# Gate products of the second block's merge computed inside the attention units

**Trace summary.** One profiled execution on the slowest core, in us unless ns is written; L12 is line 12 of the kernel. 1 busy time (PEld: TensorE's weight loads), 2 busy tenths in 40 slices (PEclk: granted clock), 3 DMA queues, 4 the chain that ended last, 5 costly groups with the idle time before them and its releaser, 6 DMA issues.

```text
span 3546.0 us, 57639 instructions
## 1 busy us (share of the span) xinstructions
PE 3172.2 (89%) x22992; PEld 2354.9 (66%) x22992; DVE 1638.5 (46%) x2555; ACT 1364.2 (38%) x1780; POOL 800.8 (23%) x487
## 2 busy tenths in 40 slices
PE   7999999969976999999999899996777699599996
PEld 5887666644434887688752687775776487388885
DVE  2110155555997333211011512345766521489996
ACT  4442245553334322344212321224332232278884
POOL 4444200000004444344420222102222234200001
PEclk9999999989998999999999997557999899799998
DMA  2222511101211222222246121000000033399996
GB/s 104 95 95 89 219 54 47 47 24 64 75 62 36 95 92 87 77 95 95 88 169 219 54 66 66 24 0 11 4 4 4 2 101 102 119 388 412 412 411 271
DMA packets 106923, 397.17 MB, mean 112 GB/s; under 512 B 11680, under 2 KB 11696, under 8 KB 106240
## 3 DMA queue, kind: packets, MB, share of 16 engines
q1 hardware_dynamic: 95040, 347.42, 27.3%
q0 software_dynamic: 8400, 35.15, 2.6%
q10 hardware_dynamic: 3312, 12.06, 0.8%
HBM read 361.55 MB, written 33.03 MB: 111 GB/s over the span
## 4 chain that ended last, share of the span: by engine, by line
PE 78%; DVE 11%; issue 6%; ACT 3%; DMA 1%; POOL 1%; DVEq 1%; ACTq 0%; SPq 0%; POOLq 0%
PE psum L222 13%; PE psum L220 13%; PE psum L221 13%; PE psum L1776 6%; PE psum L2611 4%; PE psum L2612 4%; PE psum L2613 4%; PE psum L526 3%; PE psum L1430 2%; PE psum L1113 2%; DVE mem L925 2%; PE psum L534 2%; PE psum L1410 2%; PE psum L794 1%; PE psum L557 1%
## 5 line engine op out<-in xcount | busy, mean ns | idle before, releaser
L210 POOL TENSOR_TENSOR ring_r<-ring,whi 128x1024 fp32r<-128x1024 f32 x247 | 602.3, 2448 | 1016.2 <-ACT whi L205 1016.2
L205 ACT ACTIVATE whi<-ring 128x1024 fp32r<-128x1024 f32 x247 | 255.6, 1054 | 527.5 <-DMA ring<-stream 527.3
L222 PE MATMUL psum<-xn_r,whi 128*128 128x512 f32 x1024 | 406.8, 397 | 0.0
L1776 PE MATMUL psum<-mem 64*64 64x64 f32 x9664 | 254.5, 227 | 83.9 <-issue 35.9
L2548 DVE TENSOR_TENSOR er_r<-er,eh 128x1024 fp32r<-128x1024 f32 x268 | 309.3, 1221 | 1.0 <-ACT eh L2536 0.6
L1776 PEld LDWEIGHTS psum<-mem 64*64 64x64 f32 x9664 | 234.1, 139 | 102.2 <-issue 56.2
L220 PE MATMUL psum<-ffn_xh,ring_r 128*128 128x512 f32 x704 | 280.1, 398 | 17.4 <-DVE xn_r L233 17.4
L2536 ACT ACTIVATE eh<-er 128x1024 fp32r<-128x1024 f32 x268 | 268.1, 1071 | 38.9 <-DMA er<-experts 38.6
L221 PE MATMUL psum<-ffn_xh,whi 128*128 128x512 f32 x704 | 281.6, 400 | 0.0
L794 PE MATMUL psum<-xn,ring 128*128 128x512 f32 x512 | 224.7, 599 | 8.5 <-DVE mem L732 4.3
L222 PEld LDWEIGHTS psum<-xn_r,whi 128*128 128x128 f32 x1024 | 194.2, 190 | 45.0
(11 more groups left out here) (510 smaller groups left out, 6086.7 us busy)
## 6 DMA issues: line engine op xcount, KB each, us to landing
ring<-stream SPq DMA_DIRECT2D x359, 512.0 KB, 3.5
er<-experts SPq DMA_DIRECT2D x276, 512.0 KB, 7.8
xs_dram<-zero_row POOLq DMA_DIRECT2D x1, 12288.0 KB, 40.3
xs<-xs_dram SPq DMA_DIRECT2D x23, 512.0 KB, 7.8
ys_dram<-y_t ACTq DMA_DIRECT2D x23, 512.0 KB, 6.7
mem<-rpb POOLq DMA_DIRECT2D x8, 512.0 KB, 4.5
resid<-x_t SPq DMA_DIRECT2D x1, 2048.0 KB, 7.6
spill<-resid POOLq DMA_DIRECT2D x1, 2048.0 KB, 10.7
```

Source lines behind the costliest of these rows:

```text
L205: act.activation(WHI.get(part, whi)[:, (SLAB_AT[part] + j) % RING, :, :], w, ACT.Copy).then_inc(w_hi, 1)
L210: pool.tensor_tensor(ring_r[:, s, :, :], ring[:, s, :, :], f(WHI.get(part, whi)[:, s, :, :]), ALU.subtract).then_inc(w_lo, 1)
L222: return pe.matmul(bank, hi[:, b, :], x_lo_, start=False, stop=stop, skip_group_check=True)
L1776: ins = pe.matmul(psum[o, bank, first:first + L], lhs(n)[r], rhs(n)[r], start=i == 0 if start is None else start, stop=i == len(terms) - 1 ...
```

**Old kernel.**

| | us |
|---|---|
| median of 3 runs (lowest, highest) | 3542.76 (3538.52, 3542.95) |
| the profiled execution's own time | 3547.57 |
| its span in the profile | 3546.0 |
| TensorE busy in it | 3172.2 (89%) |
| VectorE, ScalarE, GpSimd busy | 1638.5, 1364.2, 800.8 |
| mean granted TensorE clock | 0.923 |

**Reference program.**

```python
def branch_merge(gate_a, gate_b, y_a, y_b, proj_a, proj_b, w_out):
    merged = jax.nn.sigmoid(gate_a) * (y_a @ proj_a) + jax.nn.sigmoid(gate_b) * (y_b @ proj_b)
    return merged @ w_out
...
        h_x = modulate(rms_norm(x, norm1_g[l]), m_x[0], m_x[1])
        z_x = split_cols(h_x @ w_in[l])
...
        ya_c, ya_x = rwkv_mixer(z_c, z_x, ...)
        yb_c, yb_x = na_mixer(z_c, z_x, q_g[l], k_g[l], rpb[l], need_ctx=not last)
        x = x + m_x[2] * branch_merge(z_x[9], z_x[10], ya_x, yb_x, proj_a[l], proj_b[l], w_out[l])
```

**Modification.** The merge's 24 slabs become 16 of gates (`gates`) and 8 of projections (`proj`). The 16 gate slabs are used during attention: each unit gets four of a slab's eight `product`s, twelve matmuls, six ahead of its values and six behind. One gate tile is thus done in two units. ScalarE takes tanh of half of it, and the tile is stored in HBM; both sets are loaded again before the merge, which uses sigmoid(x) = (tanh(x/2) + 1) / 2 with the factor 1/2 moved into the split of the merged tile. The low input part stays in `xn` to the end of attention, and attention's scratch moves to `resid`.

```diff
-         ("merge2", 3 * DT), ("out2", DT)]
+         ("gates", 2 * DT), ("proj", DT), ("out2", DT)]
...
-        WHI = {"in2": whi2, "v2": whi2, "merge2": whi3, "out2": whi3}
+        WHI = {"in2": whi2, "v2": whi2, "gates": whi2, "proj": whi3, "out2": whi3}
...
-                    dve.tensor_tensor(resid_r[:, j, :], xn[:, j, :], f(xh2[:, j, :]), ALU.subtract).then_inc(x_lo, 1)
-
-            if n == 4:
-                dve.wait_ge(spilled, 16)
...
-                    ins = product(pe, psum[:, t % 2, :], w, k, xh2[:, k, :], resid_r[:, k, :], k == 0, k == DT - 1)
+                    ins = product(pe, psum[:, t % 2, :], w, k, xh2[:, k, :], xn_r[:, k, :], k == 0, k == DT - 1)
...
+            for n in range(3):
+                split_hi(act, "gates", n)
...
+        att = resid[:, :, :].rearrange("p a t -> p (a t)")
+        sc = att[:, 0:2 * TA].rearrange("p (b k) -> p b k", b=2)
+        pT = att[:, 2 * TA:4 * TA].rearrange("p (b k) -> p b k", b=2)
+        osb = att[:, 4 * TA:4 * TA + T].rearrange("p (q c) -> p q c", q=4)
+        stat = att[:, 4 * TA + T:4 * TA + T + 32].rearrange("p (s u) -> p s u", s=4)
+        tanh_sb = [shared[:, 11 * P + n * T:11 * P + (n + 1) * T] for n in range(2)]
+        GATES = 2 * DT
+        gate_tanh = sem("gate_tanh")
+        gate_stored = [sem(f"gate_stored{n}") for n in range(2)]
+        rb = [mem[:, at:at + 4 * T].rearrange("p (h j c) -> p h j c", h=2, j=16) for at in (65 * T, 20736)]
...
+            def store(n):
+                pool.wait_ge(gate_tanh, n + 1)
+                pool.dma_start(gates_dram[:, n, :], tanh_sb[n % 2]).then_inc(gate_stored[n % 2], 16)
+
+            pool.wait_ge(mask_in, 16)
+            biases(0)
+            for n in range(GATES):
+                split_lo(pool, "gates", n)
+                if n == 2:
+                    biases(1)
+                if n >= 4:
+                    store(n - 4)
+                if n == 8:
+                    biases(2)
+                if n == 12:
+                    biases(3)
+            for n in range(GATES - 4, GATES):
+                store(n)
...
-                if g:
+                if g % 8 == 1 and g > 8:
+                    pe.wait_ge(na_a.sem, na_a.at("y", pair(g) - 1))
+                elif g:
...
-                if p:
-                    pe.wait_ge(na_a.sem, na_a.at("y", p - 1))
                 for qt in range(4):
-                    ins = pe.transpose(psum[:, 7, qt * P:(qt + 1) * P], osb[:, qt, :], ident[:, :])
+                    ins = pe.transpose(psum[:, 4, qt * P:(qt + 1) * P], osb[:, qt, :], ident[:, :])
                 ins.then_inc(na_p.sem, 1)
+
+            def gate(g, part):
+                n, first = g // 2, 4 * (g % 2) + 2 * part
+                w = use_split(pe, "gates", n)
+                if n and first == 0:
+                    pe.wait_ge(gate_tanh, n)
+                for k in (first, first + 1):
+                    ins = product(pe, psum[:, 7, :], w, k, xh2[:, k, :], xn_r[:, k, :], k == 0, k == DT - 1)
+                if first == DT - 2:
+                    ins.then_inc(slab_used, 1)
...
                 turned_probs(g)
                 if g + 2 < UNITS:
                     scores(g + 2)
+                gate(g, 0)
+                values(g)
                 if g and g % 8 == 0:
                     turned_out(pair(g) - 1)
-                values(g)
+                gate(g, 1)
             turned_out(3)
...
+            def gate(n):
+                act.wait_ge(slab_used, SLAB_AT["gates"] + n + 1)
+                if n >= 2:
+                    act.wait_ge(gate_stored[n % 2], 16 * (n // 2))
+                act.activation(tanh_sb[n % 2], psum[:, 7, :], ACT.Tanh, scale=0.5).then_inc(gate_tanh, 1)
...
+                if g % 2:
+                    gate(g // 2)
+                elif g // 2 + 3 < GATES:
+                    split_hi(act, "gates", g // 2 + 3)
...
+            for n in range(2):
+                pool.wait_ge(gate_stored[n], 16 * DT)
+            pool.dma_start(xn[:, :, :], gates_dram[:, 1::2, :]).then_inc(gates_in[1], 16)
...
-                act.activation(xh3[:, j, :], xn[:, j, :], ACT.Copy).then_inc(m2x_act.sem, 1)
-                if j == 3:
-                    act.wait_ge(xd.sem, xd.at(0, "cen"))
-                    act.activation(ysq, yrows, ACT.Square).then_inc(s, 1)
             for q in range(4):
                 act.activation(ybh[:, q, :], yb[:, q, :], ACT.Copy).then_inc(m2x_act.sem, 1)
+            act.wait_ge(xd.sem, xd.at(0, "cen"))
+            act.activation(ysq, yrows, ACT.Square).then_inc(s, 1)
...
+            pool.dma_start(gate_a[:, :, :], gates_dram[:, 0::2, :]).then_inc(gates_in[0], 16)
...
-                pool.tensor_tensor(xn_r[:, j, :], xn[:, j, :], f(xh3[:, j, :]), ALU.subtract).then_inc(m2x_pool.sem, 1)
             for q in range(4):
                 pool.wait_ge(m2x_act.sem, m2x_act.at(0, f"b{q}"))
                 pool.tensor_tensor(ybl[:, q, :], yb[:, q, :], f(ybh[:, q, :]), ALU.subtract).then_inc(m2x_pool.sem, 1)
             for j in range(4):
-                split_lo(pool, "merge2", j)
+                split_lo(pool, "proj", j)
...
-                bank = 4 * (m % 2)
-                if m >= 2:
-                    pe.wait_ge(m2d.sem, m2d.at(m - 2, "b"))
-                for g in range(2):
-                    w = use_split(pe, "merge2", 3 * m + g)
-                    for k in range(DT):
-                        ins = product(pe, psum[:, bank + g, :], w, k, xh3[:, k, :], xn_r[:, k, :], k == 0, k == DT - 1)
-                    ins.then_inc(slab_used, 1)
-                w = use_split(pe, "merge2", 3 * m + 2)
+                bank = 2 * (m % 4)
+                if m >= 4:
+                    pe.wait_ge(m2d.sem, m2d.at(m - 4, "b"))
+                w = use_split(pe, "proj", m)
                 if m == 0:
                     pe.wait_ge(m2y_dve, 4)
-                for b, high, low in ((0, yah, yal), (1, ybh, ybl)):
+                for b, high, low in ((1, ybh, ybl), (0, yah, yal)):
                     for k in range(4):
-                        ins = product(pe, psum[:, bank + 2 + b, :], w, 4 * b + k, high[:, k, :], low[:, k, :], k == 0, k == 3)
+                        ins = product(pe, psum[:, bank + b, :], w, 4 * b + k, high[:, k, :], low[:, k, :], k == 0, k == 3)
...
+                act.activation(m2h[:, m, :], merged2[:, m, :], ACT.Copy, scale=0.5).then_inc(x_hi, 1)
...
-                    act.activation(gs[:, m % 2, g, :], psum[:, 4 * (m % 2) + g, :], ACT.Sigmoid).then_inc(m2a.sem, 1)
-                    next_slab(3 * m + 4 + g)
...
+                dve.scalar_tensor_tensor(m2l[:, m, :], merged2[:, m, :], 0.5, f(m2h[:, m, :]),
+                                         ALU.mult, ALU.subtract).then_inc(x_lo, 1)
...
+                    for b in range(2):
+                        dve.wait_ge(gates_in[b], 16)
+                dve.wait_ge(slab_used, SLAB_AT["proj"] + m + 1)
+                if m >= 2:
+                    dve.wait_ge(s, m2d.at(m - 2, "s"))
+                for b, tanh in enumerate((gate_a, xn)):
+                    dve.scalar_tensor_tensor(gs[:, m % 2, b, :], tanh[:, m, :], 1.0, psum[:, 2 * (m % 4) + b, :],
+                                             ALU.add, ALU.mult).then_inc(s, 1)
```

More of the change, by code:

```diff
@@ L63 @@
 for _n, _c in PARTS:
-    if _n in ("ffn1_in", "ffn1_out", "ffn2_in", "ffn2_out", "merge", "mix_out", "in2", "v2", "merge2", "out2"):
+    if _n in ("ffn1_in", "ffn1_out", "ffn2_in", "ffn2_out", "merge", "mix_out", "in2", "v2", "gates", "proj", "out2"):
         SPLIT_AT[_n] = _at
@@ L95, in end, with hybrid_block_kernel @@
         return len(self.value)
-def hybrid_block_kernel(nc, stream, par, x_t, vbias, gate_w, masks, ctx_t, rpb, router_w, lora, experts, spill, xs_dram, ys_dram, out):
+def hybrid_block_kernel(nc, stream, par, x_t, vbias, gate_w, masks, ctx_t, rpb, router_w, lora, experts, spill, gates_dram, xs_dram, ys_dram, out):
     ctx = ExitStack()
@@ L1168, in low @@
                     dve.wait_ge(x_hi, INPUT_AT["in2"] + j + 1)
-                    dve.tensor_tensor(resid_r[:, j, :], xn[:, j, :], f(xh2[:, j, :]), ALU.subtract).then_inc(x_lo, 1)
-            if n == 4:
-                dve.wait_ge(spilled, 16)
+                    dve.tensor_tensor(xn_r[:, j, :], xn[:, j, :], f(xh2[:, j, :]), ALU.subtract).then_inc(x_lo, 1)
             scaled(0)
@@ L1277, in block2_pe @@
                     at = slice(tt % 4 * P, tt % 4 * P + P)
-                    high, low = (xh2, resid_r) if tt < 4 else (hch, hcl)
+                    high, low = (xh2, xn_r) if tt < 4 else (hch, hcl)
                     for kk in range(2):
@@ L1370, in hybrid_block_kernel @@
         na_p = Order(sem("na_pe"), [("s", 0), ("s", 1)] + [m for g in range(UNITS) for m in
-                     [("t", g)] + ([("s", g + 2)] if g + 2 < UNITS else []) + ([("y", pair(g) - 1)] if g and g % 8 == 0 else []) + [("o", g)]]
```

(59 more changed lines are left out.)

**Estimate beforehand.** The prediction took TensorE to bound attention (at half clock) and the merge (at full clock). Gains of 90 + 8 + 2 us, less 7, gave about 93 us less: 3450 us, range 3432 to 3515 us.

**After the run.** The edit saved 2.4% of the run time.

The kernel after the change takes 3456.6 us (median of 4 runs, 3454.65 to 3459.76) against 3540.64 us of the kernel before in the same comparison (3537.9 to 3542.95): a ratio of 0.9757, 95% interval 0.9745 to 0.977, or 84.0 us less. The two profiled executions have spans of 3546.0 and 3453.3 us. That difference is 92.7 us.

What follows compares the result with a forecast made beforehand.

Steps and rivals of the forecast that it cites:

- The old work of a unit: Attention: a unit's work without the added matmuls, 6.88 us at half clock, expected to fall to about 3.5 us.
- Will the bursts lift the clock?: Attention: the gate bursts were expected to lift TensorE's clock from half to full and hold it for most of the stage.
- the other case (3616 us): Attention: bursts too thin to lift the clock, each unit 5.2 us longer, 165 us against 92 saved; slower 0.15.
- the cold case: Attention with TensorE still at half clock: an added matmul takes 0.43 us, twelve add 5.2 us a unit; slower 0.15.
- 16 slabs are worth 90 us: Merge: TensorE-bound at 5.65 us a slab, so taking 16 of 24 slabs off the path saves 90 us.
- A unit takes about 6.6 us on average, 8 us gained in attention: Attention: 3.5 us old work plus 2.8 us new, with waits about 6.6 us; 32 x 0.25 us gained, 8 us.
- 7 us lost to hand-overs and to first units at half clock: Deduction from the summed gains: 7 us for hand-overs and the first attention units at half clock.
- 2 or 3 us from the splits that went: Before the merge: without GpSimd and ScalarE splits of the normed input, a few VectorE operations may run 2 or 3 us quicker.
- The sum: Whole kernel: 90 + 8 + 2, less 7, gives about 93 us less, 3450 us.

**Why the prediction held, and where it missed.**

**The main cause.** The change takes 384 matmuls out of the merge, worth 88.4 us there at full clock (135.65 us to 47.2), and puts them into attention, where they cost nothing on balance, because they lift TensorE's granted clock in that stage from 0.50 (1.2 GHz) to 1.00 (2.4 GHz). The old work of a unit shrinks by more than the new work adds: 6.88 us before, 6.46 us with twelve matmuls more. Two runs show it from both sides. With the gate matmuls left out of the changed kernel and all else kept, the clock is 0.50, a unit without gate work takes 6.88 us, and the kernel takes 3477.61 us, 21 us longer than with them (3456.6; the attention stage alone is 22.6 us longer). With twelve matmuls per unit added to the kernel before, whose result nobody uses, it takes 3534.64 us against 3546.94, at a clock of 1.00 and 6.45 us a unit.

**Will the bursts lift the clock?** The prediction said yes, from two places in the old trace where dense matmuls had lifted it within some 5 us, and gave the other case (3616 us) a chance of 0.15. The clock was up inside the first unit. The old work of a unit, foreseen at 3.5 us at full clock, came to about 3.65 (6.46 less twelve matmuls of 0.235 us). The price that it gave the cold case, 0.43 us per matmul, was right as well: with six added matmuls per unit, the first units ran at half clock and took 9.55 us, 2.67 more than 6.88, or 0.44 us per matmul. The Trainium skill, page "TensorE: Matmul & The Clock Gate", section "What's actually happening", says that "the default state is throttled, and activity releases the throttle". This case's traces agree that work releases it, but not every kind did: before the change attention was busy 55.00 of 55 us by the profile's count and stood at 0.50 all the same; with matmuls of 128x128 by 512 columns added it stood at 1.00.

**16 slabs are worth 90 us.** The merge's matmuls measured 88.4 us less.

**A unit takes about 6.6 us on average, 8 us gained in attention.** A steady unit took 6.46 us, the first one 9.91; the stage went from 225.0 to 213.8 us and gained 11.2.

**7 us lost to hand-overs and to first units at half clock.** This term was mis-sized. The first unit cost 3.4 us (9.91 less 6.46), which the 11.2 above already hold. The merge's start cost 7.9 us by itself (a wait of 8.40 us against 0.52): with the gates gone, TensorE waits there for the last 8 us of VectorE and ScalarE steps on `ya`. So it was 11.3 us in all. With that wait moved behind the first twelve matmuls, the stretch from the end of RWKV to the output projection fell from 108.2 to 102.8 us, 5.4 less. The prediction counted hand-overs in general and did not follow what the gate products had covered.

**2 or 3 us from the splits that went.** This step failed: from the end of RWKV to TensorE's last matmul before the merge, 49.5 us became 49.9. Without the splits of the normed input, GpSimd runs less there, and some VectorE operations took less (the subtraction over 2048 columns 3.30 to 2.29 us, the first multiplications 1.4 to 0.6), but the splits of `yb` moved up into the place of those that went, and a VectorE operation of 32 columns, 0.22 us before, now takes 4.80 us while they run.

**The sum.** Forecast 93 us and 3450 us, measured 84.0 us and 3456.6 us. By the traces the two rewritten stages, attention and the stretch from the end of RWKV to the output projection, give 91.5 us: 11.2 in attention, 88.4 of merge matmuls, less 7.9 of waiting and 0.4 ahead of it, and 0.2 at the hand-over to the output projection. That this lies so near 93 is in part luck, as two misses offset each other: attention gave 11.2 us where 8 had been forecast, and the merge's side 80.3 where the other terms (90 and 2, less 7) make 85. Of what lies between 91.5 and 84.0, some 3 us are a longer last part of the kernel, of which up to 2 are matmuls of the output projection at half clock; the rest is within what the kernel before differs from one comparison to another (3540.64 to 3548.22 us), and no run assigns it.

**What to carry to other kernels.**

Look at the granted clock of each stage beside its busy share. Where TensorE paces a stage at 1.2 GHz, dense matmuls from a later stage may be taken in for nothing or less, as here, and the cheapest test is to add useless ones: six per unit made the kernel 53 us faster. Before moving work away from a place, ask which chain it was covering there, and put what doesn't need that chain first.

**What the runs showed of the hardware that was not expected.**

**Less is needed than the change used.** Bursts of three matmuls of 512 columns per half unit lifted the clock too, after three units (27 us, in one trace), and held it; bursts of six did it within 13 us of the first transposes in each of the four traces with twelve matmuls per unit. Once it was up, the stage went on at 1.00 with six matmuls per unit, and a unit took 5.06 us.

**A tiny VectorE operation can wait for a run of GpSimd operations.** The timeline of the kernel after:

```profile
2783.27 4.92 POOL L2354 TENSOR_TENSOR ybl<-mem,ybh 128x512 fp32r<-128x512 f32 x4
...
2783.43 4.80 DVE L2299 TENSOR_SCALAR mem<-mem 128x32 f32<-128x32 f32 x1
```

The 128x32 operation lasts as long as four GpSimd operations together, 4.80 us; in the other three runs built on the changed kernel it took 4.80 to 4.81 us as well, and 0.22 us in the kernel before and in the two runs built on it. Yet GpSimd ran four such subtractions there in the kernel before, too:

```profile
2797.83 7.00 POOL L2308 TENSOR_TENSOR xn_r<-xn,xh 128x512 fp32r<-128x512 f32 x4 [0.22 <-ACT xh L2227]
...
2798.92 0.22 DVE L2251 TENSOR_SCALAR mem<-mem 128x32 f32<-128x32 f32 x1
```

There the small operation came 1.09 us into the first of them, which took 1.27 us, and ended as that one did; after the change it came 0.16 us into the first, which took 1.28 us, and ended with the last. So a run of GpSimd operations beside it is not enough for the long wait, and no run here shows what is. The Trainium skill, page "SBUF — State Buffer", section "Who interferes with whom", tells of a port pair that VectorE and GpSimd share as an exclusive lock, and lists `tensor_scalar` among the operations that can ask for it. The traces fit a wait for such a lock, but do not show that it is the cause: by a lock held for one instruction alone the small operation would have come in after the first of the four, about 1.2 us, as it may have in the kernel before, and after the change it came in after the last.
